# State space stage of a fused layer kernel: a pipeline over tiles, on 64 by 64 blocks

### Which function is being tuned?

```python
def ssd_scan(xdt, adt, bm, cm):            # 8 heads of 64, 2 groups, state of 128
    X = xdt.reshape(b, nc, L, SSD_GROUPS, SSD_HPG, SSD_HEAD_DIM)      # L = 64
    A = adt.reshape(b, nc, L, SSD_GROUPS, SSD_HPG)
    Bm = bm.reshape(b, nc, L, SSD_GROUPS, SSD_STATE)
    Cm = cm.reshape(b, nc, L, SSD_GROUPS, SSD_STATE)
    a_cs = jnp.cumsum(A, axis=2)
    seg = a_cs[:, :, :, None] - a_cs[:, :, None]
    decay_ls = jnp.exp(jnp.where(causal, seg, -jnp.inf))
    cb = jnp.einsum('bclgn,bcsgn->bclsg', Cm, Bm)
    y_diag = jnp.einsum('bclsg,bclsge,bcsgep->bclgep', cb, decay_ls, X)
    decay_to_end = jnp.exp(a_cs[:, :, -1:] - a_cs)
    states = jnp.einsum('bclgn,bclge,bclgep->bcgepn', Bm, decay_to_end, X)
    chunk_decay = jnp.exp(a_cs[:, :, -1])
    # prev: the state before each chunk, h <- h * chunk_decay + states
    y_off = jnp.einsum('bclgn,bcgepn,bclge->bclgep', Cm, prev, jnp.exp(a_cs))
    return (y_diag + y_off).reshape(b, s, SSD_HEADS, SSD_HEAD_DIM)

# in ssd_mixer, around it:
    y = ssd_scan(xs * dt[..., None], dt * A, bm, cm)
    y = y + d_skip[:, None] * xs
    y = y.reshape(b, s, SSD_WIDTH) * jax.nn.silu(z)
```

### What does the change do?

`state_space` is written anew; nothing else in the kernel changes. The loop over tiles is now written out, and all engines' lists work on several tiles at a time:

- The four sums over `adt` and their exponentials are made once, 64 columns wide, for all tiles.
- The decays, CB and M are kept as the 64 by 64 blocks of the two chunks, one on partitions 0 to 63 and one on 64 to 127. The segment exponents of a tile are two matmuls of 64 by 64 by 512 where there were eight of 128 by 128 by 128; the diagonal product is 16 matmuls of 64 by 64 by 64 where there were eight of 128 by 128 by 64.
- The state updates have PSUM banks of their own (`psU`), and `steps`, `dec`, `M`, `X` and `XD` have two buffers each.
- PE reads `m.raw` directly, without ACT's copy; ACT makes `Bt` in DVE's place.
- z is loaded in two halves, which the last product of tiles 0 and 4 waits for; v is waited for by SP alone, at the end of the block.

```diff
 def state_space(nc, m, a):
 
-    W = SH * SHD
+    OFF = TAPS - 1
     with ExitStack() as ctx:
         sem = lambda n: nc.alloc_semaphore(fresh(n))
         sb = lambda n, s, d=F32: ctx.enter_context(nc.sbuf_tensor(n, s, d))
-        cur = m.b1[:, 4, :].rearrange("p (c n) -> p c n", c=KT)
-        later = m.b1[:, 5, :].rearrange("p (h n) -> p h n", h=SH)
-        dec = m.b1[:, 6, :].rearrange("p (h n) -> p h n", h=SH)
-        M = m.b1[:, 7, :].rearrange("p (h n) -> p h n", h=SH)
-        adt, dt, es, es_next = sb("adt_now", [P, SH]), sb("dt_now", [P, SH]), sb("decays", [P, 4, SH]), sb("decays_next", [P, 4, SH])
-        X, XE, XD = sb("x_dt", [P, SH, SHD]), sb("x_to_end", [P, SH, SHD]), sb("x_skip", [P, SH, SHD])
-        Bt, CB = sb("b_tokens", [P, SG, SN]), sb("cb", [P, SG, P])
+        halves = lambda i: [m.b1[:, i, u * HALF:(u + 1) * HALF].rearrange("p (h n) -> p h n", h=SH) for u in range(2)]
+        steps, dec, M = halves(5), halves(6), halves(7)
+        es = sb("decays", [P, 4, TT * SH])
+        own_upto, own_after = sb("own_upto", [P, CH]), sb("own_after", [P, CH])
+        X = [sb(f"x_dt{u}", [P, SH, SHD]) for u in range(2)]
+        XD = [sb(f"x_skip{u}", [P, SH, SHD]) for u in range(2)]
+        XE, Bt, CB = sb("x_to_end", [P, SH, SHD]), sb("b_tokens", [P, SG, SN]), sb("cb", [P, SG, CH])
         S, S_mid, tmp, y = sb("ssd_state", [P, SH, SHD]), sb("ssd_mid", [P, SH, SHD]), sb("ssd_tmp", [P, SH, SHD]), sb("ssd_y", [P, SH, SHD])
         psT = ctx.enter_context(nc.psum_tensor("ps_tokens", [P, 2, HALF], F32))
-        psS = ctx.enter_context(nc.psum_tensor("ps_small", [P, 4, SH], F32))
-        psG = ctx.enter_context(nc.psum_tensor("ps_seg", [P, SH, P], F32))
+        psS = ctx.enter_context(nc.psum_tensor("ps_small", [P, 4, P], F32))
+        psG = ctx.enter_context(nc.psum_tensor("ps_seg", [P, SH, CH], F32))
+        psU = ctx.enter_context(nc.psum_tensor("ps_ends", [P, 2, HALF], F32))
         psY = ctx.enter_context(nc.psum_tensor("ps_diag", [P, SH, SHD], F32))
         psZ = ctx.enter_context(nc.psum_tensor("ps_off", [P, SH, SHD], F32))
...
+        z_arrived, v_arrived = [sem(f"z_arrived{u}") for u in range(2)], sem("v_arrived")
         block = ctx.enter_context(nc.Block())
         heads = lambda v: v[:, :, None].to_broadcast([P, SH, SHD])
+        es_of = lambda i, p: heads(es[:, i, p * SH:(p + 1) * SH])
         group = lambda g: slice(g * HPG, (g + 1) * HPG)
...
+        rows = lambda c: slice(c * CH, (c + 1) * CH)
+        tokens = lambda p, c=None: slice(OFF + p * P, OFF + (p + 1) * P) if c is None else \
+            slice(OFF + p * P + c * CH, OFF + p * P + (c + 1) * CH)
+        by_head = lambda bank: bank.rearrange("p (h n) -> p h n", h=SH)
 
         @block.sync
         def _(sp):
...
+            z_src, v_src = (d.rearrange("(t p) n -> p t n", p=P) for d in (m.z_dram, m.v_dram))
+            for u in range(2):
+                sp.dma_start(m.z[:, 4 * u:4 * u + 4, :], z_src[:, 4 * u:4 * u + 4, :]).then_inc(z_arrived[u], 16)
+            sp.dma_start(m.v, v_src).then_inc(v_arrived, 16)
+            for u in range(2):
+                sp.wait_ge(z_arrived[u], 16)
+            sp.wait_ge(v_arrived, 16)
 
         @block.scalar
         def _(act):
...
+            def seg_exp(p):
                 act.wait_ge(seg_ready, p + 1)
...
+                if p >= 2:
+                    act.wait_ge(M_ready, p - 1)
+                act.activation(dec[p % 2], psG[:, :, :], ACT.Exp).then_inc(dec_ready, 1)
+
+            def b_tokens(p):
+                act.wait_ge(T_ready, p + 1)
+                if p:
+                    act.wait_ge(upd_ready, p)
+                act.activation(Bt[:, :, :], psT[:, 1, 0:2 * P].rearrange("p (g n) -> p g n", g=SG), ACT.Copy).then_inc(bt_made, 1)
+
+            act.wait_ge(small_ready, 1)
+            act.activation(es[:, :, :], psS[:, :, 0:TT * SH], ACT.Exp).then_inc(es_made, 1)
+            seg_exp(0)
+            b_tokens(0)
+            seg_exp(1)
+            for p in range(TT):
+                if p + 1 < TT:
+                    b_tokens(p + 1)
+                if p + 2 < TT:
+                    seg_exp(p + 2)
 
         @block.tensor
         def _(pe):
...
+            def seg(p):
+                pe.wait_ge(W_ready, p + 1)
+                if p:
+                    pe.wait_ge(dec_ready, p)
+                for c in range(2):
+                    last = pe.matmul(psG[rows(c), :, :], own_after[rows(c), :], steps[p % 2][rows(c)], start=True, stop=True)
+                last.then_inc(seg_ready, 1)
+
+            def turn(p):
+                if p:
+                    pe.wait_ge(xs_read, p)
+                    pe.wait_ge(bt_made, p)
+                for c in range(4):
+                    pe.transpose(psT[:, 0, c * P:(c + 1) * P], m.raw[:, c, tokens(p)], m.ident[:, :])
+                for g in range(SG):
+                    pe.transpose(psT[:, 1, g * P:(g + 1) * P], m.raw[:, 4 + g, tokens(p)], m.ident[:, :])
+                if p == 0:
+                    pe.wait_ge(es_made, 1)
+                for g in range(SG):
+                    for c in range(2):
+                        last = pe.matmul(psS[rows(c), g, 0:CH], m.raw[:, 4 + g, tokens(p, c)],
+                                         m.raw[:, 6 + g, tokens(p, c)], start=True, stop=True)
+                last.then_inc(T_ready, 1)
+
+            def update(p):
+                pe.wait_ge(x_ready, p + 1)
+                pe.wait_ge(bt_made, p + 1)
+                pe.wait_ge(state_ready, p + 1)
+                for g in range(SG):
+                    for c in range(2):
+                        last = pe.matmul(psU[:, c, g * 2 * P:(g + 1) * 2 * P], Bt[rows(c), g, :], XE[rows(c), group(g), :],
+                                         start=True, stop=True)
+                last.then_inc(upd_ready, 1)
+
+            def off(p, c, state, ready, done):
+                pe.wait_ge(ready, p + 1)
+                if p:
+                    pe.wait_ge(off_read, p)
+                for g in range(SG):
+                    last = pe.matmul(psZ[rows(c), group(g), :], m.raw[:, 6 + g, tokens(p, c)], state[:, group(g), :],
+                                     start=True, stop=True)
+                last.then_inc(done, 1)
+
+            def diag(p):
+                pe.wait_ge(M_ready, p + 1)
+                if p:
+                    pe.wait_ge(y_read, p)
                 for h in range(SH):
...
+                    for c in range(2):
+                        last = pe.matmul(psY[rows(c), h, :], M[p % 2][rows(c), h, :], X[p % 2][rows(c), h, :], start=True, stop=True)
                 last.then_inc(diag_ready, 1)
...
+
+            adt = m.adt[:, :, :].rearrange("p t h -> p (t h)")
+            for i, mask in enumerate((m.upto[:, :], m.after[:, :], m.chunk_ones[:, 0, :], m.chunk_ones[:, 1, :])):
+                last = pe.matmul(psS[:, i, 0:TT * SH], mask, adt, start=True, stop=True)
+            last.then_inc(small_ready, 1)
+            turn(0)
+            pe.wait_ge(masks_made, 1)
+            seg(0)
+            seg(1)
+            for p in range(TT):
+                update(p)
+                off(p, 0, S, state_ready, off0_ready)
+                if p + 1 < TT:
+                    turn(p + 1)
+                diag(p)
+                off(p, 1, S_mid, mid_ready, off_ready)
+                if p + 2 < TT:
+                    seg(p + 2)
 
         @block.vector
         def _(dve):
...
+            def weighted_steps(p):
+                if p >= 2:
+                    dve.wait_ge(seg_ready, p - 1)
+                dve.tensor_tensor(steps[p % 2], own_upto[:, None, :].to_broadcast([P, SH, CH]),
+                                  m.adt[:, p, :, None].to_broadcast([P, SH, CH]), ALU.mult).then_inc(W_ready, 1)
+
+            def by_tokens(p):
                 dve.wait_ge(T_ready, p + 1)
...
+                xs = by_head(psT[:, 0, :])
+                dve.tensor_tensor(X[p % 2][:, :, :], xs, heads(m.dt[:, p, :]), ALU.mult)
+                dve.tensor_tensor(XD[p % 2][:, :, :], xs, heads(m.d_skip), ALU.mult)
+                dve.tensor_tensor(CB[:, :, :], psS[:, 0:SG, 0:CH],
+                                  own_upto[:, None, :].to_broadcast([P, SG, CH]), ALU.mult).then_inc(xs_read, 1)
+
+            def to_end(p):
+                dve.tensor_tensor(XE[:, :, :], X[p % 2][:, :, :], es_of(1, p), ALU.mult).then_inc(x_ready, 1)
+
+            def within(p):
                 dve.wait_ge(dec_ready, p + 1)
                 for g in range(SG):
...
+                    last = dve.tensor_tensor(M[p % 2][:, group(g), :], dec[p % 2][:, group(g), :],
+                                             CB[:, g, None, :].to_broadcast([P, HPG, CH]), ALU.mult)
+                last.then_inc(M_ready, 1)
+
+            for c in range(2):
+                dve.tensor_copy(own_upto[rows(c), :], m.upto[rows(c), rows(c)])
+                last = dve.tensor_copy(own_after[rows(c), :], m.after[rows(c), rows(c)])
+            dve.drain()
```

(60 more changed lines are left out.)

15 lines of the change are left out of this document (removed).

### What does the profiler show before the change?

The page is one execution under the profiler, slowest core; times in us unless marked ns, Lnnn a source line. Parts: engine busy times, 40 slices in busy tenths (PEclk is TensorE's granted clock), DMA queues, the critical chain, the costliest instruction groups (busy, mean ns, idle before and its releaser), DMA issues. The chain is left out here.

```text
span 2897.0 us, 30711 instructions
## 1 busy us (share of the span) xinstructions
PE 2420.5 (84%) x11073; PEld 1719.0 (59%) x11073; DVE 1186.1 (41%) x2189; ACT 761.4 (26%) x1221; POOL 116.4 (4%) x163
## 2 busy tenths in 40 slices
PE   5999864887887877669997878879799988699897
PEld 4688632674322322247885666658688776588675
DVE  3420156553111111163432554535566633567623
ACT  3221124310000000083221105531344421344321
POOL 0000000003111111000000000001000000000000
PEclk9999877987999999879997558979799999799999
DMA  4011201447999999552143000013333223233232
GB/s 152 30 44 62 84 0 58 151 154 289 418 415 416 411 406 415 234 193 77 58 130 131 0 5 23 10 73 124 131 94 94 94 102 108 88 94 94 87 114 83
DMA packets 157328, 416.22 MB, mean 144 GB/s; under 512 B 21304, under 2 KB 66591, under 8 KB 140861
## 3 DMA queue, kind: packets, MB, share of 16 engines
q1 hardware_dynamic: 139964, 371.07, 34.4%
q0 software_dynamic: 17280, 44.07, 4.4%
HBM read 389.61 MB, written 45.38 MB: 150 GB/s over the span
## 5 line engine op out<-in xcount | busy, mean ns | idle before, releaser
L2570 PE MATMUL ps_up<-big_rounded,weight_ring_rounded 128*128 128x512 f32 x2112 | 496.4, 397 | 16.8 <-DVE weight_ring_rounded L2452 16.8
L2570 PEld LDWEIGHTS ps_up<-big_rounded,weight_ring_rounded 128*128 128x128 f32 x2112 | 400.2, 190 | 112.6 <-issue 8.8
L1411 PE MATMUL ps_hid<-big,gatheredT 128*64 128x512 f32 x1024 | 262.0, 670 | 76.2 <-DMA big<-in_moe_w_dram 74.8
L2693 PE MATMUL ps_down<-weight_ring_rounded,hidden_rounded 128*128 128x512 f32 x1056 | 249.3, 398 | 24.1 <-DVE weight_ring_rounded L2452 24.1
L2452 DVE TENSOR_TENSOR weight_ring_rounded<-weight_ring,weight_ring_rounded 128x1024 fp32r<-128x1024 f32 x132 | 160.4, 1223 | 237.8 <-ACT weight_ring_rounded L2446 236.4
L2693 PEld LDWEIGHTS ps_down<-weight_ring_rounded,hidden_rounded 128*128 128x128 f32 x1056 | 201.3, 191 | 72.1 <-DVE weight_ring_rounded L2452 25.0
L1411 PEld LDWEIGHTS ps_hid<-big,gatheredT 128*64 128x64 f32 x1024 | 90.0, 154 | 247.1 <-issue 245.3
L2446 ACT ACTIVATE weight_ring_rounded<-weight_ring 128x1024 fp32r<-128x1024 f32 x132 | 138.4, 1057 | 237.4 <-DMA weight_ring<-in_w_down_dram 172.9
L360 PE MATMUL ps_mix_in<-big_rounded,weight_ring_rounded 128*128 128x512 f32 x768 | 179.5, 395 | 0.0
L360 PE MATMUL ps_gla_in<-weight_ring_rounded,big_rounded 128*128 128x512 f32 x768 | 178.6, 395 | 0.0
L315 DVE TENSOR_TENSOR weight_ring_rounded<-weight_ring,weight_ring_rounded 128x2048 fp32r<-128x2048 f32 x30 | 68.3, 2289 | 253.2 <-ACT weight_ring_rounded L310 253.1
(11 more groups left out here) (417 smaller groups left out, 3010.7 us busy)
## 6 DMA issues: line engine op xcount, KB each, us to landing
big<-in_moe_w_dram SPq DMA_DIRECT2D x192, 1024.0 KB, 20.6
weight_ring<-in_w_up_dram SPq DMA_DIRECT2D x176, 256.0 KB, 3.0
weight_ring<-in_w_down_dram SPq DMA_DIRECT2D x88, 256.0 KB, 2.8
ada_piece<-in_w_ada_dram POOLq DMA_DIRECT2D x32, 512.0 KB, 4.2
weight_ring<-in_gla_w_in_dram SPq DMA_DIRECT2D x12, 1024.0 KB, 5.0
weight_ring<-in_w_in_dram SPq DMA_DIRECT2D x12, 1024.0 KB, 6.5
big<-in_x_dram SPq DMA_DIRECT2D x16, 512.0 KB, 8.5
contribution_now<-contributions SPq DMA_DIRECT2D x16, 512.0 KB, 4.8
```

The costliest lines, as they stand in the source:

```text
L1411: last = pe.matmul(B.psU[rows_of_half(h), s, :].rearrange("p (w n) -> p w n", w=2), B.xT[s][:, k, rows_of_half(h)], m.w13[u][:, :, k, :], ...
L2570: last = pe.matmul(ps[:, 4 * s + n, :], R(weights[i][:, k, c * P:(c + 1) * P]), R(m.hT[j](2 * q + k)), start=(q == k == i == j == 0), stop ...
L2693: last = pe.matmul(ps[:, t, c, :], u[i][:, k, t * P:(t + 1) * P], R(weights[j][:, c, :]), start=(k == i == j == 0), stop=(k == FT - 1 and ...
```

### How fast was the old version?

| | |
|---|---|
| time, median of 3 runs | 2896.05 us |
| the profiled execution, its own time | 2898.73 us |
| its span in the profile | 2897.0 us |
| PE busy | 2420.5 us (84%) |
| PEld busy | 1719.0 us (59%) |
| DVE busy | 1186.1 us (41%) |
| ACT busy | 761.4 us (26%) |
| mean granted TensorE clock, share of full speed | 0.891 |
| state space stage, DVE's first copy to its last product | 1572.53 to 1735.46 us of the span |

### Faster or slower?

Run time went down by 2.7%.

The changed kernel takes 2813.73 us, median of 4 runs (2811.67 to 2816.23), against 2894.55 us for the kernel before on the same chip: a ratio of 0.9732 (95% interval 0.9709 to 0.9756), 81 us less. The profiled execution took 2813.97 us, with a span of 2812.2 us.

What follows compares the result with a forecast made beforehand. PE and DVE largely taking turns through eight serial tiles was the bound; at 11.5 us a tile the stage takes 103 us against 162.9, 60 us less, 74 with the loads, 71 after unseen waits: 2825 us, range 2806 to 2843.

Steps and rivals of the forecast that it cites:

- The bound: State space stage: nothing is full, eight tiles go one after another, PE and DVE largely take turns; 20.4 us a tile.
- DVE's part: Chain closing a tile: DVE's products up to the next weighted steps, near 5 us.
- PE's part: Chain closing a tile: segment sums, update, first off product and transposes, near 8 us at the low clock.
- The clock: PE's granted clock in the stage: may rise from 0.50; 13 us a tile at 1.2 GHz, 10 us at 2.4 GHz.
- The pitch: Time of one tile in the state space stage: 11.5 us, between 13 and 10 us.
- The sum's step that failed: Stage total: tiles at 11.5 us, with 8 us of filling and 3 of draining, 103 us against 162.9.
- The term of the loads: Start of the stage: the wait for z and v leaves the path, first tiles run under the loads; about 14 us.
- The 3 us set aside for unseen waits: Taken off the stage's forecast gain of 74 us for waits not seen, leaving 71 us.
- The strongest rival: In-order queues still make PE and DVE alternate: 22 us a tile, 187 us against 177, ending at 2906 us; slower 0.03.

### Why was the prediction right, and which of its steps were off?

Main cause of the outcome: the kernel takes 81 us less (ratio 0.9732) because the state space stage takes 91.4 us where it took 177.9. Three things carry that, and the pipeline over tiles, in whose name the kernel was rewritten, is not one of them: with the order of before put back the stage takes 85.2 us. First, the wait for z and v: put back alone it makes the stage 16.8 us longer. Second, the clock of TensorE, 0.50 before and 0.80 after. Third, work taken off the chain that leads through one tile: ACT's copy, which stood between the segment exponents and the transposes, the sums of each tile, and the 128 by 128 forms. The chain of one tile in the kernel before (start us, us, engine, line; lines between are left out):

```profile
1585.70 2.09 PE L2095 MATMUL ps_tokens<-x_to_end,b_tokens 64*128 64x256 f32 x8 [1.00 <-DVE x_to_end L2134]
...
1594.95 3.76 PE L2075 MATMUL ps_seg<-upto,big 128*128 128x128 f32 x16
...
1598.75 1.02 ACT L2054 ACTIVATE big<-ps_seg 128x1024 f32<-128x1024 f32 x1 [3.42 <-PE ps_seg L2075]
1599.67 1.05 ACT L2059 ACTIVATE big<-big 128x1024 f32 x1
...
1600.77 1.11 PE L2082 MATMUL ps_tokens<-ident,big 128*128 128x128 f32 x4 [2.06 <-ACT big L2059]
...
1603.20 0.69 DVE L2126 TENSOR_TENSOR x_dt<-ps_tokens,dt_now 128x512 f32<-128x512 f32 x1 [6.75 <-PE ps_tokens L2086]
```

PE works without a gap from the state update at 1585.70 to the end of the segment matmuls at 1598.71, and again from 1600.77 to 1603.17: 15.4 of the 20.4 us are PE at 1.2 GHz. ACT has 2.1 and DVE 2.9 of them, with the handing over. The handing over takes 0.1 us at most each time, so the loop over tiles, which the change wrote out, costs nothing that shows on this chain.

By single tiles the gain can be told apart. The kernel before with two matmuls added to each tile that nobody reads takes 14.3 us a tile where the clock is full: 6.1 us of 20.4 are the clock alone. With the order of work and the 128 by 128 forms of before put back together a tile takes 11.7 us at the full clock: 2.6 us less for what else was taken off the chain. The sums for each tile put back on that cost 0.9 us a tile, and ACT's copy put back on it 0.9 in its shortest tile; 0.8 are left, of which DVE's copies of Bt and of the decays are 0.4 (2.1 us from the start of `x_dt` to that of `x_to_end`, and 1.7 without them); the other 0.4 were not followed. The small forms in the old order bring the tile to 9.5 us. The changed kernel stands at 11.3, at a mean clock of 0.80.

What raised the clock is shown in part. With the order and the 128 by 128 forms of before put back together it is 0.94, and the stage takes 106.7 us, so 71.2 of the 86.5 us are there without the small forms. The sums put back on that give 0.89 and a stage 8.1 us longer, the copy 0.78 and 22.8 us. With the 16.8 us of the loads these add up to 154 us. No run has all of it put back at once, so it is not shown that together they hold the clock at 0.50 and make the last 24 us up to 177.9.

**The bound was read rightly.** The prediction said that PE and DVE largely take turns, and that the chain closing a tile would run over the segment sums, the update, the first off product and the transposes on PE, then over DVE's products up to the next weighted steps. The timeline shows just that chain. DVE's part was put near 5 us and took 4.9. PE's part was put near 8 us at 1.2 GHz and took 5.8 to 5.9 us in four tiles and 7.1 to 7.2 in two, since only its first two or three groups ran at 1.2 GHz. The segment matmuls were put at 1.7 us a tile and took 1.7; the diagonal product was to lose nearly 1 us a tile and lost 2.2 (27.7 to 9.8 us for eight tiles), the clock included. At the full clock a tile was put at 10 us, bound by DVE; with PE's wait of 2.9 us filled it takes 9.4, DVE busy 18.8 us in 20.

**The clock was called rightly as a term, and its size was partly luck.** The pitch, the distance from one tile to the next, was put at 11.5 us, halfway between 13 at the low clock and 10 at the full one, because the attention stage, equally busy, had the full clock; it is 11.3 us at a mean clock of 0.80. That the clock is mixed has a reason that the prediction did not name: it falls in or right behind one wait of each tile (below). How much hangs on the clock shows in the kernel before with the two unread matmuls in each tile: the stage fell from 177.9 to 142.5 us with nothing taken away, so 35 us were to be had by the clock alone, which was there 0.91 where it had been 0.50. The Trainium skill, in "TensorE: Matmul & The Clock Gate", under "What's actually happening", says that "the default state is throttled, and activity releases the throttle"; that run agrees. The busy share alone does not tell the clock: PE was recorded busy 34.6 us in 40 before and never left 1.2 GHz from 1580 to 1720 us, and the kernel in the old order with all the small forms is busy 13.6 us in 20 at 1.00.

**The sum's step that failed is the count of tiles and ends.** It took eight pitches of 11.5 us, 92 us, and 11 us of filling and draining, 103 us. Between eight tiles there are seven distances, the first of them 8.1 us and the other six 11.3: 76.0 us. The ends are 15.4 us: 4.8 from the block's start to DVE's first `x_to_end`, 10.6 from its eighth to the block's end. That makes 91.4 us, 12 less than the forecast.

**The term of the loads was nearly right.** It was put at 14 us, the idle time of DVE. With the wait put back the first `x_to_end` comes 14.2 us later; the stage is 16.8 us longer, most of the rest in the first tile, which then starts at 1.2 GHz. The 3 us set aside for unseen waits were not seen in the stage, which gave 86.5 us where 74 were forecast. The kernel was forecast to gain 71 us and gains 81, and 2813.7 us lies inside the range of 2806 to 2843.

**The strongest rival was priced wrongly.** It said that if PE and DVE still alternate a tile costs the sum of both, 12.5 + 9.5 = 22 us, and the kernel ends slower. With the old, alternating order on the new operations the pitch is 9.6 us and the kernel takes 2808.2 us, no more than the changed one, at a clock of 0.96 where the 12.5 us were for 0.50. That is not the whole of it: adding the busy times of two engines counted as serial what was not: in the old order DVE adds up y while PE makes the segment sums of the next tile, and there DVE is busy 18 to 19 us in 20. The kernel before spoke against such a sum already: PE is busy 17.3 us a tile there and DVE 10.8, together 28, and the tile takes 20.4.

**What the prediction did not see: the new order costs a little.** PE's in-order queue puts the segment matmuls of the tile after next at the end of each tile, where they wait 2.9 us for DVE's weighted steps. In four of the six tiles with this wait the clock falls to 1.2 GHz over it, and the segment matmuls start at it (1.97 us where 1.08 is possible); in the other two it falls within them (1.31 and 1.38 us). The state update behind them takes 1.69 to 2.08 us where 1.14 is possible. With the wait filled by matmuls that nobody reads the clock is 1.00 and the stage 82.7 us instead of 91.4. The Trainium skill, in "TensorE: Matmul & The Clock Gate", under "HAM oscillation — how this bites in real kernels", describes a matmul kernel in which TensorE is throttled again in each wait for a DMA. The trace shows the like once a tile, at a wait for VectorE. At the full clock the two orders are nearly equal, 9.35 us a tile in the new and 9.47 in the old; as written the new one is 6.2 us worse in the stage.

### What carries over to other kernels?

Before a pipeline is built over tiles, follow one tile through the engines and take off the chain what doesn't belong there: here a copy and four narrow sums in each tile cost 22.8 and 8.1 us when each was put back, and all reordering lost 6.2. Look for a wait for transfers in front of the first tile; here it was 16.8 us. Price the granted clock as a term of its own: the same off product took 1.97 us at 0.50 and 1.08 at 1.00, and two matmuls that nobody reads, placed in TensorE's waits, show how much of such a reserve counts in the stage. In an in-order queue, don't end a tile on the operation whose input comes last.

### What did the runs show of the hardware?

- A stage in which TensorE is recorded busy 86% of the time ran at 1.2 GHz from 1580 to 1720 us, and one busy 68% at 2.4 GHz. The first consists of matmuls of 128 by 128 weights with 8 to 128 columns for the most part. Why this doesn't raise the clock isn't settled: with ACT's copy and the early wait for the loads left out, and DVE's small copies too, the same forms run at 0.89, and without the sums for each tile as well at 0.94.
- One copy of 1.05 us in the path of each tile cost 2.8 us a tile, since the clock fell during the stage from 0.83 to 0.64.
- In the changed kernel TensorE waits 2.9 us in each of six tiles. Before every one of these waits the off product takes 1.08 us, as at 2.4 GHz, and the state update soon after it 1.69 to 2.08 us, where the full clock gives 1.14. With the waits filled the clock is 1.00.
- Matmuls on separate quarters of the array overlap. In the kernel before with unread matmuls added, whose row is below, two instructions of 64 rows, 64 columns of weights and 512 columns take 1.07 us at the full clock; in the segment sums of the changed kernel, with its wait filled by unread matmuls, four of them, two on rows 0 to 63 and two on rows 64 to 127, take 1.08 us:

```profile
1601.91 1.07 PE L2094 MATMUL ps_filler<-big,after 64*64 64x512 f32 x2
```

The Trainium skill, in "TensorEngine Tiling (Array Packing)", under "Key Properties", says that different tiles can execute their loads and matmuls in parallel; these two times agree.
